# Latent attention's accumulator in a bank of its own, four small products for the sums, the input copied by tiles, output weights loaded earlier

### What is the reference?

```python
qm = mla_q(cq, l, P, True)                      # 6 heads of 96
km, vm = mla_kv(ckv_n, krope, l, P, True)       # 2048 new keys
kc, vc = mla_kv(ckv_ctx, krope_ctx, l, P, False) # 256 cached keys
o_m = blocked_attention(qm, jnp.concatenate([kc, km], 1), jnp.concatenate([vc, vm], 1), MLA_SCALE)
o_m = o_m.reshape(B, T, D_MLA) * jax.nn.silu(g_m)
return x + gate * (jnp.concatenate([o_r, o_n, o_m], -1) @ P['w_out'][l])
```

### What was edited?

Six things. The accumulator keeps `ps_o` for itself, and the transposed output and the sums go to `ps_m`, where the minima are turned too; the next accumulation waits for the lifted copy (`o_moved`), and the turning of the minima waits for the normalising. The sums are folded by four products of `fold` with `sums` (32 columns of weights, 2 columns moved), without GpSimd and with four buffers for the sums. Within a step the lift comes after the exponentials, the lowest before the turn, the normalising and the `back` at the last quarter. The turned probabilities have five buffers. The input's first two tiles are copied in the modulation stage, the others beneath the projection, one by one (in both layers). The output weights are loaded from the third query tile of the latent attention on, one of eight blocks with each tile.

```diff
-                pool.dma_start(d["stream"][0:TOK, :], d["x"]).then_inc(misc_out, 16)
+                pool.dma_start(d["stream"][0:2 * P, :], d["x"][0:2 * P, :]).then_inc(misc_out, 16)
...
+                            sp.wait_ge(x_copied[(t + 1) % 2], 16 * ((t + 1) // 2))
                         sp.dma_start(x[:, (t + 1) % 2, :], d["stream"][bass.ds(stream_row + (t + 1) * P, P), :]).then_inc(x_in[(t + 1) % 2], 16)
                     if t > 2:
...
+
+                for t in range(2, NT):
+                    if t > 3:
+
+                        pool.wait_ge(xn_done, t - 2)
+                        pool.wait_ge(x_copied[t % 2], 16 * (t // 2 - 1))
+                    pool.dma_start(d["stream"][t * P:(t + 1) * P, :], d["x"][t * P:(t + 1) * P, :]).then_inc(x_copied[t % 2], 16)
+                for p in range(2):
+                    pool.wait_ge(x_copied[p], 16 * ((NT - 1 - p) // 2))
...
-    SLOTS, N_RAW, N_T = 3, 3, 4
+    SLOTS, N_RAW, N_T, N_S = 3, 3, 5, 4
...
-        sums = sb("t_sums", [P, 2, 2, Q])
-        spread = sb("t_spread", [P, 2, 2, Q, W])
+        sums = sb("t_sums", [P, N_S, 2, Q])
...
+        def pair_at(u, lag):
+
+            return (u - lag) // 2 if u >= lag and (u - lag) % 2 == 0 and (u - lag) // 2 < n_pairs else None
...
+                    if 1 < t < 2 + KD:
+                        sp.dma_start(w_out[:, t - 2, :], d["w_out"][bass.ds(l, 1), (t - 2) * P:(t - 1) * P, :]
+                                     .rearrange("a p n -> (a p) n")).then_inc(w_in, 16)
+                sp.wait_ge(w_in, 16 * KD)
...
-                for i in range(n_pairs):
-                    pool.wait_ge(exp_done, 2 * Q * (i + 1))
-                    if i > 1:
-
-                        pool.wait_ge(back_done, i - 1)
-                    for e in range(2):
-                        last = nc.gpsimd.tensor_tensor(spread[:, i % 2, e, :, :], fold[:, :].unsqueeze(1).broadcast_to([P, Q, W]),
-                                                       sums[:, i % 2, e, :].unsqueeze(2).broadcast_to([P, Q, W]), ALU.mult)
-                    last.then_inc(spread_done, 1)
-                    if i >= HP + 3 and i % HP == 0:
-                        store(i // HP - 2)
-                for t in range(NQ - 2, NQ):
...
+                    if e == 0 and i >= N_S:
+
+                        act.wait_ge(back_done, i - N_S + 1)
                     act.drain()
                     for j in range(Q):
                         nc.scalar.activation(raw[:, u % N_RAW, j, :, :], raw[:, u % N_RAW, j, :, :], ACT.Exp, scale=-1.0, bias=top[:, u % 2, j:j + 1],
...
                 for u in range(n_steps):
-                    if ended(u) is not None:
-                        lift(ended(u))
                     if 0 < u <= n_units:
                         exp(u - 1)
+                    if pair_at(u, LAG_V + 1) is not None:
+                        lift(pair_at(u, LAG_V + 1))
...
                 def normalise(o):
                     t, hp = pairs[o]
                     dve.wait_ge(back_done, o + 1)
-                    nc.vector.reciprocal(rsum[:, :], ps_o[:, 2 * P:2 * P + 2])
+                    nc.vector.reciprocal(rsum[:, :], ps_m[:, 3 * P:3 * P + 2])
                     if t > 1 and hp == 0:
 
                         dve.wait_ge(out_sent[t % 2], 16 * (t // 2))
                     dve.drain()
-                    nc.vector.tensor_tensor(out[:, t % 2, 2 * hp:2 * hp + 2, :], ps_o[:, P:2 * P].rearrange("p (h e) -> p h e", e=HD),
+                    nc.vector.tensor_tensor(out[:, t % 2, 2 * hp:2 * hp + 2, :], ps_m[:, 2 * P:3 * P].rearrange("p (h e) -> p h e", e=HD),
                                             rsum[:, :].unsqueeze(2).broadcast_to([P, 2, HD]), ALU.mult).then_inc(out_done, 1)
...
                             move(u, j)
+                        if j == 0 and 0 < u <= n_units:
+                            lowest(u - 1)
+                        if j == Q - 1 and pair_at(u, LAG_V + 2) is not None:
+                            normalise(pair_at(u, LAG_V + 2))
                         if 0 <= u - LAG_T < n_units:
                             turn(u - LAG_T, j)
-                        if j == 0 and 0 < u <= n_units:
-                            lowest(u - 1)
-                        if j == 2 and ended(u) is not None:
-                            normalise(ended(u))
 
...
                         pe.wait_ge(top_done, u)
+                    if u >= LAG_V + 2:
+
+                        pe.wait_ge(out_done, (u - LAG_V - 2) // 2 + 1)
                     nc.tensor.transpose(ps_m[0:Q, 0:P], part[:, u % 2, :], ident[:, :]).then_inc(part_turned, 1)
 
...
 
-                            pe.wait_ge(out_done, i)
+                            pe.wait_ge(o_moved, i)
                     for k in range(half * HALF, (half + 1) * HALF):
...
-                def back(o):
-
-                    pe.wait_ge(spread_done, o + 1)
+                def back(o, u):
+
+                    pe.wait_ge(exp_done, 2 * Q * (o + 1))
                     pe.wait_ge(o_moved, o + 1)
-                    for e in range(2):
-                        nc.tensor.matmul(ps_o[:, 2 * P + e:2 * P + e + 1], spread[:, o % 2, e, :, :].rearrange("p q c -> p (q c)"), ones[:, :],
+                    pe.wait_ge(top_done, min(u, n_units))
+                    if o > 0:
+                        pe.wait_ge(out_done, o)
+                    for j in range(Q):
+                        nc.tensor.matmul(ps_m[j * W:(j + 1) * W, 3 * P:3 * P + 2], fold[:, :], sums[:, o % N_S, :, j],
                                          start=True, stop=True)
-                    nc.tensor.transpose(ps_o[:, P:2 * P], oT[:, :], ident[:, :]).then_inc(back_done, 1)
+                    nc.tensor.transpose(ps_m[:, 2 * P:3 * P], oT[:, :], ident[:, :]).then_inc(back_done, 1)
 
                 pe.wait_ge(ident_in, 16)
-                pe.wait_ge(filled, 1)
+                pe.wait_ge(fold_done, 1)
                 for u in range(n_steps):
                     for j in range(Q):
                         if u < n_units:
                             score(u, j)
                         if j == 0 and 0 < u <= n_units:
                             turn_part(u - 1)
-                        if j == 1 and ended(u) is not None:
-                            back(ended(u))
                         if j == 2 and 0 < u <= n_units:
                             turn_low(u - 1)
+                        if j == Q - 1 and pair_at(u, LAG_V + 2) is not None:
+                            back(pair_at(u, LAG_V + 2), u)
                     if LAG_V <= u < LAG_V + n_units:
                         multiply((u - LAG_V) // 2, u % 2)
 
...
                         pe.wait_ge(mT_done, tile.n * 2 + 2)
-                        if tile.t == 0:
-                            pe.wait_ge(w_in, 16 * KD)
                         if tile.t > 1:
...
                 phase_scans(core, l, local)
             with core.phase():
                 phase_neighbourhood(core, l, local)
-        with ExitStack() as mem:
-            keys = LatentKeys(core, mem)
-            for phase in (phase_latent_keys, phase_context_attention, phase_latent_attention):
+        with ExitStack() as mem_w:
+            w_out = mem_w.enter_context(nc.sbuf_tensor("e_w", [P, KD, D], F32))
+            with ExitStack() as mem:
+                keys = LatentKeys(core, mem)
+                for phase in (phase_latent_keys, phase_context_attention):
+                    with core.phase():
+                        phase(core, l, keys)
                 with core.phase():
-                    phase(core, l, keys)
-        with core.phase():
-            phase_output(core, l)
+                    phase_latent_attention(core, l, keys, w_out)
+            with core.phase():
+                phase_output(core, l, w_out)
```

More of the change, by code:

```diff
@@ L279, in phase_projection @@
         cache_out = core.sem("a_cache_out")
+        x_copied = [core.sem(f"a_x{p}_copied") for p in range(2)]
         groups = [range(0, 4), range(4, 6), range(6, 10), range(10, 14), range(14, 16)]
@@ L351, in _ @@
                 sp.wait_ge(cache_out, 64)
+            @block.gpsimd
+            def _(pool):
+                for t in range(2, NT):
[5 more added lines that the diff above has]
+                    pool.wait_ge(x_copied[p], 16 * ((NT - 1 - p) // 2))
             @block.scalar
@@ L2055, in _, with phase_latent_attention @@
                         turns(t - 2)
-def phase_latent_attention(core, l, keys):
+def phase_latent_attention(core, l, keys, w_out):
     nc, d = core.nc, core.dram
@@ L2072, in phase_latent_attention @@
     LAG_T, LAG_V = 2, 4
-    n_steps = n_units + LAG_V + 3
+    n_steps = n_units + LAG_V + 1
     with ExitStack() as mem:
@@ L2078, in phase_latent_attention @@
         zero = sb("t_zero", [P, 2, HALF * W])
-        ones = sb("t_ones", [P, 1])
         fold = sb("t_fold", [P, W])
@@ L2094, in phase_latent_attention @@
         ps_m = mem.enter_context(nc.psum_tensor("t_ps_m", [P, CHUNK], F32))
```

(36 more changed lines are left out.)

### What did one profiled run look like?

One profiled execution on the slowest core, in us unless ns is written; L12 is line 12 of the kernel. 1 busy time (PEld: TensorE's weight loads), 2 busy tenths in 40 slices (PEclk: granted clock), 3 DMA queues, 4 the chain that ended last, 5 costly groups with the idle time before them and its releaser, 6 DMA issues. The chain is left out here.

```text
span 6243.4 us, 153672 instructions
## 1 busy us (share of the span) xinstructions
PE 5548.6 (89%) x66428; PEld 3421.0 (55%) x66428; DVE 3091.6 (50%) x7020; ACT 1888.7 (30%) x4296; POOL 804.5 (13%) x896
## 2 busy tenths in 40 slices
PE   5999996898798699997989999959898987999979
PEld 1444443888666455554434444448886654555544
DVE  0233333444475677775312333344445675777733
ACT  0111111333255544442111111123333553444411
POOL 0000000444240000000000000023342300000000
PEclk9999997999899899998999999979999998999999
DMA  7311112222311200002441111132222121000043
GB/s 245 111 53 51 50 50 70 88 77 82 99 41 40 66 12 12 13 13 87 148 144 49 50 50 50 47 91 90 77 73 78 56 62 29 13 14 12 11 151 114
DMA packets 336940, 416.38 MB, mean 67 GB/s; under 512 B 103958, under 2 KB 263958, under 8 KB 335246
## 3 DMA queue, kind: packets, MB, share of 16 engines
q1 hardware_dynamic: 317360, 332.27, 16.5%
q0 software_dynamic: 18864, 74.33, 3.6%
q10 hardware_dynamic: 48, 0.05, 0.0%
HBM read 263.23 MB, written 143.33 MB: 65 GB/s over the span
## 5 line engine op out<-in xcount | busy, mean ns | idle before, releaser
L585 PE MATMUL a_ps_p<-a_w,a_hT 128*128 128x512 f32 (+1 forms) x3808 | 1604.5, 582 | 0.6 <-DVE a_hT L439 0.6
L585 PEld LDWEIGHTS a_ps_p<-a_w,a_hT 128*128 128x128 f32 x3808 | 720.6, 190 | 846.7 <-issue 819.5
L2238 PE MATMUL t_ps_s<-l_kT_all,t_qT 96*32 96x288 f32 x12288 | 884.8, 413 | 15.0 <-DMA t_qT<-mla_q 15.0
L2180 DVE CUSTOM_DVE_ANT_0 t_raw<-t_ps_s,t_zero 128x576 f32<-128x576 f32 x768 | 566.4, 737 | 320.7 <-PE t_ps_s L2238 307.7
L2158 ACT ACTIVATE t_raw<-t_raw,t_top 128x576 f32<-128x576 f32 x768 | 586.0, 764 | 16.8 <-issue 1.4
L2196 DVE STREAM_TRANSPOSE t_probsT<-t_raw 128x576 f32<-128x576 f32 x768 | 587.8, 766 | 0.1
L397 ACT ACTIVATE a_proj<-a_ps_p 128x512 f32<-128x512 f32 (+1 forms) x238 | 139.4, 586 | 1320.0 <-PE a_ps_p L585 1313.5
L2238 PEld LDWEIGHTS t_ps_s<-l_kT_all,t_qT 96*32 96x32 f32 x12288 | 334.2, 109 | 284.4 <-issue 50.6
L2536 PE MATMUL e_ps_y<-e_w,e_mT 128*128 128x512 f32 x1088 | 477.6, 597 | 13.1 <-DMA e_w<-w_out 13.1
L2264 PE MATMUL t_ps_o<-t_probsT,l_v_all 128*64 128x128 f32 x6912 | 418.9, 275 | 77.7 <-DVE t_out L2206 77.7
L2264 PEld LDWEIGHTS t_ps_o<-t_probsT,l_v_all 128*64 128x64 f32 x6912 | 376.2, 137 | 167.4 <-DVE t_probsT L2196 122.8
(11 more groups left out here) (299 smaller groups left out, 8175.3 us busy)
## 6 DMA issues: line engine op xcount, KB each, us to landing
s_feat<-conv_rwkv SPq DMA_DIRECT2D x68, 704.0 KB, 5.1
m_w<-w_mod SPq DMA_DIRECT2D x12, 2048.0 KB, 8.0
a_w<-w_in SPq DMA_DIRECT2D x12, 2048.0 KB, 18.6
conv_rwkv<-a_cv SPq DMA_DIRECT2D x34, 640.0 KB, 2.9
feat_attn<-a_fT SPq DMA_DIRECT2D x34, 576.0 KB, 3.4
a_x<-stream SPq DMA_DIRECT2D x34, 512.0 KB, 3.8
e_x<-stream POOLq DMA_DIRECT2D x34, 512.0 KB, 6.2
e_mix<-mix_tok SPq DMA_DIRECT2D x34, 512.0 KB, 5.6
```

The costliest lines, as they stand in the source:

```text
L585: mm = nc.tensor.matmul(ps_p[c % 4][:, 0:hi - lo], hT[:, k, :], w[:, k, lo:hi], start=(k == 0), stop=(k == KD - 1))
L2180: nc.vector.tensor_tensor_reduce(raw[:, u % N_RAW, j, :, :], ps_s[:, n % SLOTS, :, 0:HALF * W], zero[:, :, :], -1.0, 3.0e38, ALU.add, ALU. ...
L2238: mm = nc.tensor.matmul(ps_s[rows, n % SLOTS, a, 0:HALF * W], qT[:, t % 2, 2 * hp + e, j * W:(j + 1) * W], kT[:, a * HALF:(a + 1) * HALF, ...
```

### How fast was the old version?

| | before |
|---|---|
| time, median of 3 (lowest to highest) | 6272.8 us (6262.0 to 6273.8) |
| profiled execution, its own time | 6244.8 us |
| its span | 6243.4 us |
| busy over the span: TensorE, VectorE, ScalarE, GpSimd | 89%, 50%, 30%, 13% |
| mean granted TensorE clock | 0.96 |
| 2500 to 2600 us, in the latent attention of the first layer: TensorE, VectorE, ScalarE, GpSimd busy | 95.1, 78.1, 44.3, 5.6 us |
| granted clock in that stretch | 1.00 |
| 2900 to 3000 us, start of the first output stage: TensorE busy, granted clock | 71.3 us, 0.83 |
| 0 to 20 us: TensorE busy, share of the DMA engines busy, GB/s | 0.0 us, 0.91, 308 |

### What was expected?

TensorE was taken to bound the latent attention. Savings of 75 + 24 + 13 + 29 us less 5 for contention made 136 us, so 6272.8 us became 6137 us, range 6095 to 6185.

### Did it help?

The edit saved 2.5% of the run time.

| | before | after |
|---|---|---|
| time, median of four each (lowest to highest) | 6269.5 us (6262.0 to 6273.8) | 6108.8 us (6104.7 to 6116.8) |
| ratio, 95% interval | | 0.9746, 0.9731 to 0.9760 |
| profiled execution, its own time; span | 6244.8; 6243.4 us | 6110.4; 6109.1 us |
| 2500 to 2600 us: TensorE, VectorE, ScalarE, GpSimd busy | 95.1, 78.1, 44.3, 5.6 us | 100.0, 85.1, 50.4, 1.4 us |
| mean granted TensorE clock | 0.96 | 0.957 |

What follows compares the result with a forecast made beforehand.

Steps and rivals of the forecast that it cites:

- main cause: In the latent attention, TensorE was taken as the bound, busy 95.1 us in a 100 us stretch.
- The wait for the normalising: Latent attention: values' products would need only the lifted accumulator, not the previous pair's normalising; 75 of 78 us saved.
- the sums' term: Latent attention: narrow products for the row sums at 0.35 us a set, 17 instead of 29.0 us a layer; 24 us saved.
- The start of the kernel: With an eighth of the input copy left ahead, the first product starts near 13 us instead of 42.27; 29 us saved.
- The contention beneath the projection: Projection, both layers: copies of the other tiles contend with the input weights' loads; 5 us added.
- The output weights: Output stage: the 6.5 us wait for its weights at its start goes, twice; 13 us saved.
- The way to slower: Latent attention: minima's transposition held up 2 us in each of 96 pairs, 192 us, giving 6330 us; chance of slower 0.03.

### Why was the prediction right, and where its sum was off?

136 us less were forecast and 160.8 us measured (6108.8 us against 6137); direction and main cause were right, the terms were not all well sized. The forecast fell short by 36 us in the latent attention and asked 12 us too much of the rest, so a part of its error cancelled.

**Main cause.** The latent attention gave 134 us (122 to 145) when it was changed alone. In it TensorE is the bound: it was busy 95.1 us in 100 before and 100.0 after. Its pair of heads went from 15.29 to 13.86 us, of which 0.89 us are the wait for the normalising, 0.40 us the cheaper sums and 0.14 us their new place.

**The wait for the normalising, forecast 75 us, was about 84 us.** The forecast said that the values' products would need only the lifted accumulator, and that the normalising would no longer be waited for. That is what happened: the idle time before those products was 38.9 us in a layer and is 0.0 us after, and the normalising now ends 1.7 us behind the start of the products that used to wait for it. The term was taken from the idle column, 0.81 us a pair; by starts the delay was 0.89 us. The way out was that accumulator, transposed output and sums no longer share a bank. The Trainium skill, in "PSUM — Partial Sum Buffer", under "PSUM bank collisions raise a hardware error", asks for a wait by bank and quadrant, not by address, between TensorE's write and another engine's read. By that rule the wait had to stay as long as VectorE read the same bank; no run here let the two collide.

With only that wait put back in the new kernel, banks, narrow products and order as they are, it took 292 us more, 1.0212 of the kernel before. So in this order the separate bank and the narrow products don't make the kernel faster without the release by the lift. This run doesn't price the wait of the old order, though: in the new order VectorE normalises later in a step, the wait is 1.87 us a pair instead of 0.89, and it slows the clock besides (below). Nor was the wait taken out alone in the old order. Its 84 us are read from the timeline, and they fit: the attention's 134 us less the 36 us of the sums leave 98, and 84 and 13 us for the place are 97.

**The step that failed: the sums' term, forecast 24 us, was 38 us, and 13 us for the place were not forecast at all.** The row sums were made by wide products and are now made by four narrow ones. These were priced at 0.35 us a pair from the small products that turn the minima, and set against the 29.0 us of busy time of a layer. In the timeline four of them delay the next start by only 0.15 us, and they start 0.11 us earlier behind the scores. With the old wide products put back the pair took 0.40 us more, and the kernel 36 us. The sums and the transposed output also no longer stand between two blocks of scores, which is worth another 0.14 us a pair, 2.08 against 2.22 us for the two; this is read from the two timelines and wasn't tried alone.

**The start of the kernel, forecast 29 us, was 22.9 us,** since the first product started at 19.4 us and not at 13. Two weight blocks of 2 MB and the shortened copy of 1 MB still come together there, and in the first 20 us the DMA engines were busy for 0.93 of the time at 226 GB/s (308 before); that this is the reason is argued, not tried. **The contention beneath the projection, forecast 5 us, was 9 us:** TensorE's wait for the first normalised tile went from 17.2 to 22.7 us in the first layer and from 28.2 to 31.7 us in the second. With the first two copies held back until the first tile was normalised it was 17.3 and 28.6 us. The copy by tiles alone gave 11 us (2 to 19). In the second layer the copies serve nothing: the loop over layers runs the same code twice, and GpSimd writes the input to the stream's first rows again, while the projection reads the rows behind them, where the first layer's output lies. No run left them out.

**The output weights, forecast 13 us, gave 13 us (4 to 22) alone;** the traces show 11.4 us, since a wait of 0.9 us for ScalarE's copy comes next.

**The way to slower did not occur.** The forecast feared that the minima's transposition would wait for the normalising. TensorE's waits in the first latent attention after (in total, times, longest) show nothing of the kind, 1.6 us in two waits, both for VectorE's minima (`t_part`):

```profile
PE t_ps_s L2242 <- DMA t_qT<-mla_q: 8.1, 1, 8.1
PE t_ps_m L2253 <- DVE t_part L2184: 1.6, 2, 1.0
PE t_ps_m L2285 <- issue: 0.8, 2, 0.4
```

By the parts measured alone the sum is 134 + 11 + 13 = 158 us, and the whole change gave 159. The two agree, though the intervals of the parts leave some 17 us open to either side. By the traces it is 135 + 22.9 - 9 + 11.4 = 160 us. The two profiled executions differ by 134 us only: the one of before ran 25 us below the median of its timed runs, and the scans, whose code is the same, took 14 us less in it than in the one of after.

### What carries over to other kernels?

When the bounding engine waits for a last reader, ask which of the things that share the buffer that reader really reads, and give the rest a place of its own; the long accumulation should wait for its lift alone. Price a short operation on a pipelined engine by the distance between the starts around it, its neighbour in front included, rather than by its busy time, and see what it separates. A background copy that starts together with a stage can delay that stage's first load through the issuing queue; start it after the first tile.

### What did the runs show of the hardware?

**An idle of 1.80 us in every pair halved TensorE's clock; idles of 0.81 us, and one of 1.50 us, didn't.** With the wait for the normalising put back, each pair's idle of 1.80 us brought the granted clock to 0.50 (1.2 GHz), and it was back at 1.00 (2.4 GHz) about 3 us after work resumed; the products took 3.45 us instead of 2.11. That cost 1.34 us beside each wait. The mean granted clock was 0.90 from 2500 to 2600 us, where it was 1.00 in the kernels before and after. The idle stretch itself, in three windows (stretch, length, busy of PE, PEld, DVE, ACT and POOL with counts, then the granted clock):

```profile
2509.70:2510.20 0.50, 0.00 (x0) 0.00 (x0) 0.50 (x2) 0.50 (x3) 0.00 (x0) 1.00 0.00 0
2510.20:2510.70 0.50, 0.00 (x0) 0.00 (x0) 0.50 (x2) 0.50 (x2) 0.00 (x0) 1.00 0.00 0
2510.70:2511.40 0.70, 0.00 (x0) 0.00 (x0) 0.63 (x5) 0.70 (x3) 0.00 (x0) 0.61 0.00 0
```

In the kernel before, where the idle was 0.81 us in each pair, and once 1.50 us near the stage's end, the clock stayed at 1.00. Short windows there, the idle stretch and the products behind it, for both lengths:

```profile
2617.30:2618.10 0.80, 0.04 (x4) 0.00 (x0) 0.73 (x4) 0.80 (x5) 0.00 (x0) 1.00 0.00 0
2618.20:2619.20 1.00, 1.00 (x20) 1.00 (x22) 1.00 (x3) 1.00 (x3) 0.00 (x0) 1.00 0.00 0
```

```profile
2888.40:2889.90 1.50, 0.04 (x5) 0.00 (x0) 1.43 (x5) 1.31 (x4) 0.00 (x0) 1.00 0.00 0
2889.95:2891.00 1.05, 1.05 (x20) 1.05 (x22) 1.05 (x2) 1.05 (x4) 0.00 (x0) 1.00 0.00 0
```

The length of the idle alone doesn't decide it: in the idle of 1.80 us the clock was already down before the last 0.4 us of it, and the idle of 1.50 us went by without a fall. What else decides, these runs don't show.

The Trainium skill, in "TensorE: Matmul & The Clock Gate", under "Part 1: The HAM clock gate", names the two levels, 1.2 GHz after idling and 2.4 GHz when busy; the 0.50 and 1.00 of this trace agree.

**Untouched stages vary.** Counted from their own products (`s_ps` from `s_XT` and `s_Araw`) to the next stage's first score product, the scans took 586.8 and 582.9 us in the two layers of the profiled execution of before, 591.5 and 592.0 us after, 583.9 to 590.0 us in the runs with the attention, the copy or the weights changed alone and with the wide sums, and 592.4 to 601.5 us in the last two, with the wait put back and with the copies held back. The code of this stage is the same in all, and why it varies stays open. So a difference of 10 us between two single traces isn't read as an effect of the change.
